# Two-layer hybrid block on one core: modulation groups moved between TensorE and VectorE, and the perceptron's products reordered

## The chip, the cores and the metric

One Trainium2 chip, one NeuronCore. The time of a kernel is the device time in microseconds of one execution of the whole program, and the median of several runs is what is compared. The engines are called PE (TensorE, matmuls; its weight loads are listed as PEld), DVE (VectorE), ACT (ScalarE), POOL (GpSimd) and SP (SyncE, which here only issues transfers). Each runs its own program in order, and they wait for one another by semaphores.

## The reference, cut to what matters

256 context tokens and 256 latent tokens of width 1024 pass two layers. All is f32.

```
for l in range(2):
    mod_lat = silu(c) @ w_ada[l] + b_ada[l]          # 6 x 1024 numbers for the latents
    mod_ctx = silu(c_ctx) @ w_ada[l] + b_ada[l]      # and 6 x 1024 for the context
    sh1, sc1, gt1, sh2, sc2, gt2 = split(mod, 6)
    p = (rms_norm(x, g_norm1) * (1 + sc1) + sh1) @ w_in[l]
    outs = four mixers of p (two attentions, a linear recurrence, a neighbourhood attention)
    x = x + gt1 * ((sum of gates_i * (outs_i @ w_branch_i)) @ w_out[l])
    x = x + gt2 * (square(relu((rms_norm(x, g_norm2) * (1 + sc2) + sh2) @ w_mlp1[l])) @ w_mlp2[l])
return rms_norm(x of the latents, g_final)
```

In the last layer the context's tokens are needed only up to the mixers, so of the context's modulation there only the first 2 x 1024 numbers (sh1, sc1) are used.

## The kernel before

Tokens lie along the free axis and channels along the partitions, so x is eight tiles of 128 x 512. Weights come as "panels" of 128 x 1024 (512 KB): eight blocks of 128 x 128 for TensorE. SP loads them in the order in which TensorE's program asks for them, through a ring of six slots (panel_ring). It loads panel n into the slot of panel n - 6 once TensorE has begun the panel that follows that one (panels_begun).

**Modulation.** The 6 x 1024 modulation numbers of a layer are made in 12 groups of 4 panels (stage_ada): 32 narrow matmuls with silu(c) as weights fill a row in PSUM, ACT copies it to ada_rows, TensorE transposes it, DVE adds the bias. One such group of a panel's 8 x 4 matmuls comes in four steps of 8 matmuls and a fifth step for the transpose. Groups 0 to 3 feed norm1, 4 and 5 the gate after the mixers, 6 to 9 norm2, 10 and 11 the gate after the perceptron (derive, in the changed kernel, makes the scales from them).

**Order.** Each stage is a generator per engine, and place(stage, n) appends n of its steps to a plan that all engines follow. So the order in each engine's program is set by hand, in layer(). In layer 0 the linear recurrence (stage_pair, "the scan" below, 455 to 960 us) is a chain of small matmuls with DVE and ACT between them. Its waits on TensorE are covered by "others", a list of gate and branch projections and of modulation groups, which fill() deals out evenly over the ticks of the four head pairs (24 ticks each, CORE_FILL). Before, 17 groups are in that list: 4 to 11 of layer 0 and 0 to 8 of layer 1.

**Seams.** After the output projection (stage_out) come the sums of squares over channels (token_sums, matmuls with ones), a root on ACT, a reciprocal on DVE, a spread over the partitions (norm_cols, TensorE), scaling on DVE (stage_scale) and modulation on ACT and DVE (stage_modulate); then the perceptron can start. The same stands between the perceptron and layer 1's norm1. Group 9 of layer 1 is dealt into the first of these seams, group 10 into the second (late_group), and group 11 into layer 1's own.

**Layer 0's perceptron** (stage_mlp7) uses Strassen's seven products. It runs 32 units of 7 products (m1 to m7) of 4 matmuls 128 x 256 each: units 0 to 15 are the up projection, 16 to 31 the down projection, where four units add into one pair of output tiles. A unit has two panels (w1, w2, each two blocks a11, a12 and a21, a22). POOL makes five sums of the blocks: sum_2 (for m2), sum_5 (for m5), two differences, written into the panels themselves, and a sum for m1. TensorE waits for them by the semaphore "weights", five counts a unit; POOL begins a unit when its two panels have landed and m1 of the unit two before is done. In the order m2, m5, m3, m7, m4, m6, m1 a panel counts as begun at m3 (w1) and m4 (w2). In the up projection DVE adds the products, squares and sums; in the down projection it has work only after every fourth unit.

Of the kernel before, what the change touches and what calls it, by code (L numbers as in the profile page):

```python
# [7 lines left out]
P = 128  # L8
D_MODEL, DEPTH = 1024, 2
# [29 lines left out]
ARENA = 41288  # L39
SLOTS = 6  # L40


VEC = {}
# [37 lines left out]
def _lay_panels(w_ada, w_in, w_branch, w_out, w_mlp1, w_mlp2):  # L81

    out = np.zeros((DEPTH, N_PANELS, P, KT, P), w_in.dtype)
    for l in range(DEPTH):
# [11 lines left out]
        cols(w_ada[l], 0, N_ADA)  # L96
# [154 lines left out]
def build(nc, x_t, c_cols, panels, vectors, small_b, small_c, bias_d, const_g, const_t, const_r, out_t):  # L251
# [148 lines left out]
    class Panels:  # L400


        def __init__(self):
            self.order = []

        def take(self, l, at):

            n = len(self.order)
            self.order.append((l, at))
# [4 lines left out]
    panels_begun = sem("panels_begun")  # L414
    early_in = [sem(f"early_in_{g}") for g in range(4)]
    early = carve(EARLY, 16, PANEL).rearrange("p n (k m) -> p n k m", k=KT)
    stream = Panels()

# [50 lines left out]

    c_in, small_in, x_in = sem("c_in"), sem("small_in"), [sem(f"x_in_{n}") for n in range(2)]  # L470
    mod_ready = sem("mod_ready")


    def stage_start():
        silu_done, c_tanh, padded = sem("silu_done"), sem("c_tanh"), sem("c_padded")
# [37 lines left out]
    def stage_ada(l, groups, rows=None, turned=None, late=False):  # L513
# [8 lines left out]
        def pe(e):  # L522
            for n, g in enumerate(groups):
                ps = rows.take(e, row_of(n))
                if l == 0 and g < 4:
                    four = [early[:, 4 * g + j, :, :] for j in range(4)]
                    e.wait_ge(early_in[g].h, 64)
                else:
# [5 lines left out]
                for k in range(KT):  # L534
                    for j, w in enumerate(four):
                        p = mm(ps[32 * j:32 * j + 32, :P], csil_wide[:, k, :], w[:, k, :], k == 0, k == KT - 1)
                        if (l or g >= 4) and ((k == 0 and j == 0) or (k == KT - 1 and j < 3)):
                            p.then_inc(panels_begun.h, 1)
# [16 lines left out]
        def dve(e):  # L555
            for n, g in enumerate(groups):
# [6 lines left out]
                if g in (3, 9):  # L563
                    a = g // 9
                    gain = vec[:, l, VEC["g2" if a else "g1"]:VEC["g2" if a else "g1"] + KT].unsqueeze(2).broadcast_to([P, KT, 2])
                    nc.vector.scalar_tensor_tensor(sc_h[:, l, a, :, :], mod[:, l, 8 + 24 * a:16 + 24 * a, :], 1.0, gain,
                                                   ALU.add, ALU.mult).then_inc(mod_ready.h, 1)
                    e.wait_ge(mod_ready.h, mod_ready.at(4 * l + (3 if a else 1)))
                if g == 5:
                    nc.vector.tensor_scalar(half_gate[:, l, :, :], mod[:, l, 16:24, :], 0.5, None, ALU.mult).then_inc(mod_ready.h, 1)  # L570
                    e.wait_ge(mod_ready.h, mod_ready.at(4 * l + 2))
                if g == 11:
                    nc.vector.tensor_copy(mod_last[:, l, :, :], mod[:, l, 40:48, :]).then_inc(mod_ready.h, 1)
                    e.wait_ge(mod_ready.h, mod_ready.at(4 * l + 4))
# [84 lines left out]
    def stage_modulate(name, l, which, tok, scaled, ready):  # L659

        def act(e):
            e.wait_ge(mod_ready.h, mod_ready.at(4 * l + (3 if which else 1)))
# [1151 lines left out]
    def stage_out(l, tok, y, summed, reloaded, scanned, acc):  # L1814
# [49 lines left out]
        def dve(e):  # L1864
            if reloaded is not None:
                e.wait_ge(reloaded.h, 16)
            e.wait_ge(mod_ready.h, mod_ready.at(4 * l + 2))
# [10 lines left out]
    def stage_mlp(l, tok, hid, relu, ready, acc):  # L1878
# [50 lines left out]
        def dve(e):  # L1929
# [6 lines left out]
            e.wait_ge(mod_ready.h, mod_ready.at(4 * l + 4))  # L1936
# [9 lines left out]
    def stage_mlp7(l, tok, at, ready, closed):  # L1946
# [4 lines left out]
        hid, hx, wx, cx, acc = (at[a] for a in ("hid7", "hx", "wx", "cx", "rstd"))  # L1951
        NU, ND = N_UP // 2, KT // 2
        inputs, weights, m1_done, hid_ready = (sem("mlp7_" + a, t) for a, t in (
            ("inputs", 5), ("weights", 10 * NU), ("m1_done", 2 * NU), ("hidden", NU)))
        m3_full, m4_full, m6_full, m3_copied, m67_copied, emptied = (sem("mlp7_" + a, NU + ND) for a in (
            "m3_full", "m4_full", "m6_full", "m3_copied", "m67_copied", "emptied"))
        residual_done, squared, added, sums_full = sem("mlp7_residual", ND), sem("out_squared", KT), sem("out_added", KT - 2), sem("norm_sums", 1)
        loaded = {}
# [12 lines left out]
        def m1_bank(v):  # L1971
            return psum[:, 6, 256 * (v % 2):256 * (v % 2) + half]
# [569 lines left out]
```

## Time and profile before

| | us |
|---|---|
| median of 3 runs | 2458.38 (2457.55 to 2458.41) |
| profiled execution | 2453.69 |
| its span | 2451.9 |
| PE busy | 2374.6 (97%) |
| DVE, ACT, POOL busy | 970.4, 599.8, 321.1 |
| mean granted TensorE clock | 0.993 of full |

The span is from the first to the last instruction of the profiled execution; its own time is 1.8 us longer. Of TensorE, "clock" is the granted clock as a share of full speed. Each matmul of the program is two MATMUL records in the trace.

### The profile page before, as it was taken

How to read it: one execution, taken by the hardware profiler on the slowest of the kernel's cores; microseconds unless marked ns; L12 is line 12 of the kernel's file. 1: busy time of each engine (PE TensorE's matmuls, PEld its weight loads, DVE VectorE, ACT ScalarE, POOL GpSimd, SP SyncE). 2: the span in 40 equal slices, each digit the busy share in tenths (PEclk: the TensorE clock that was granted, in tenths of full speed). 3: DMA queues.
4: the chain of work that ended last, by engine and by line, in shares of the span. 5: the costliest groups of instructions: out<-in, count | busy, mean ns of one | idle time of the engine just before them, and what ended most of it. 6: DMA issues, size and time to landing. Idle time of an engine off the chain costs nothing.

```text
span 2451.9 us, 50063 instructions
## 1 busy us (share of the span) xinstructions
PE 2374.6 (97%) x22472; PEld 1628.3 (66%) x22472; DVE 970.4 (40%) x1854; ACT 599.8 (24%) x1246; POOL 321.1 (13%) x247
## 2 busy tenths in 40 slices
PE   6999999999999999999999999999999999999998
PEld 3554564456555555447888887656667767788887
DVE  2552324244545442127773222532454666422101
ACT  3263323132222221001000002342333333211100
POOL 0000000000101000006666551010000110000000
PEclk9999999999999999999999999999999999999999
DMA  7201111233232335223222224212122122245453
GB/s 293 61 18 69 46 59 43 95 97 131 86 128 83 122 115 181 76 77 104 86 86 86 86 86 159 69 65 85 59 87 63 63 62 63 80 146 172 155 152 106
DMA packets 64404, 239.03 MB, mean 97 GB/s; under 512 B 7008, under 2 KB 8048, under 8 KB 63424
## 3 DMA queue, kind: packets, MB, share of 16 engines
q1 hardware_dynamic: 61824, 220.23, 27.8%
q0 software_dynamic: 2368, 15.61, 1.7%
q8 instruction: 178, 2.92, 0.5%
q14 instruction: 34, 0.28, 0.0%
HBM read 234.76 MB, written 1.05 MB: 96 GB/s over the span
## 4 chain that ended last, share of the span: by engine, by line
PE 94%; DVE 2%; issue 1%; ACT 1%; DMA 1%; SPq 1%; POOL 0%; DVEq 0%; ACTq 0%; POOLq 0%
PE psum L420 91%; PE psum L720 2%; DMA arena<-panels 1%; SPq L2504 0%; DVE arena L1169 0%; ACT arena L762 0%; DVE arena L1425 0%; DMA panel_ring<-panels 0%; ACT arena L772 0%; DVE arena L1736 0%; DVE arena L1442 0%; DVE arena L1440 0%; DVE arena L1703 0%; DVE softmax_stats L737 0%; DVE normed L647 0%
## 5 line engine op out<-in xcount | busy, mean ns | idle before, releaser
L420 PE MATMUL psum<-normed,panel_ring 128*128 128x256 f32 (+1 forms) x2880 | 971.2, 484 | 5.4 <-ACT normed L670 1.8
L420 PEld LDWEIGHTS psum<-normed,panel_ring 128*128 128x128 f32 x2880 | 530.8, 190 | 325.9 <-issue 272.9
L420 PE MATMUL psum<-arena 64*64 64x64 f32 (+6 forms) x14040 | 608.9, 252 | 23.3 <-issue 13.7
L420 PEld LDWEIGHTS psum<-arena 64*64 64x64 f32 (+3 forms) x14040 | 433.1, 139 | 247.5 <-issue 181.8
L420 PE MATMUL psum<-arena,panel_ring 128*128 128x256 f32 (+1 forms) x2048 | 550.4, 422 | 2.7 <-issue 2.7
L420 PEld LDWEIGHTS psum<-arena,panel_ring 128*128 128x128 f32 x2048 | 384.4, 190 | 128.5 <-issue 84.7
L737 DVE TENSOR_REDUCE softmax_stats<-psum 128x1 f32<-128x512 f32 (+1 forms) x144 | 83.6, 599 | 171.7 <-PE psum L420 170.4
L762 ACT ACTIVATE arena<-psum,softmax_stats 128x512 f32<-128x512 f32 (+1 forms) x144 | 87.7, 612 | 211.2 <-PE psum L720 102.5
L1169 DVE SCALAR_TENSOR_TENSOR arena<-arena,psum 128x512 f32<-128x512 f32 (+1 forms) x64 | 35.3, 552 | 141.1 <-PE psum L420 127.0
L1154 ACT ACTIVATE arena<-psum 128x512 f32<-128x512 f32 (+1 forms) x64 | 31.3, 490 | 221.2 <-PE psum L420 221.2
L2137 DVE TENSOR_TENSOR arena<-arena,psum 128x512 f32<-128x512 f32 x20 | 13.7, 686 | 172.3 <-PE psum L420 172.3
L1703 DVE COPY_PREDICATED arena<-arena,psum 128x256 f32<-128x256 uint32 x80 | 34.8, 493 | 116.0 <-PE psum L420 115.9
L1661 POOL COPY arena<-arena 128x512 f32<-128x512 f32 x16 | 19.7, 1261 | 463.8 <-PE psum L420 453.6
L2081 POOL TENSOR_TENSOR arena<-panel_ring 128x512 f32<-128x512 f32 x32 | 40.5, 1265 | 289.4 <-DMA panel_ring<-panels 153.9
L1668 POOL TENSOR_TENSOR arena<-arena 128x512 f32<-128x512 f32 x32 | 40.9, 1309 | 283.7 <-ACT arena L1626 283.7
L720 PEld LDWEIGHTS psum<-const_global,arena 128*128 128x128 f32 x480 | 52.6, 141 | 34.2 <-issue 31.2
L420 PEld LDWEIGHTS psum<-panel_ring,normed 128*128 128x128 f32 x640 | 72.6, 192 | 1.4 <-issue 1.3
L772 ACT ACTIVATE arena<-psum 128x512 f32<-128x512 f32 (+1 forms) x144 | 67.5, 526 | 24.5 <-PE psum L720 24.4
L420 PE MATMUL psum<-panel_ring,normed 128*128 128x128 f32 x640 | 73.2, 275 | 0.0
L2122 ACT ACTIVATE arena<-psum 128x512 f32<-128x512 f32 x20 | 11.9, 597 | 246.5 <-PE psum L420 246.5
L720 PE MATMUL psum<-const_global,arena 128*128 128x128 f32 x480 | 67.3, 279 | 0.0
L744 DVE TENSOR_SCALAR arena<-arena,softmax_stats 128x512 f32<-128x512 f32 (+1 forms) x144 | 63.9, 444 | 5.1
(194 smaller groups left out, 1811.8 us busy)
## 6 DMA issues: line engine op xcount, KB each, us to landing
panel_ring<-panels SPq DMA_DIRECT2D x398, 512.0 KB, 3.5
arena<-panels SPq DMA_DIRECT2D x16, 512.0 KB, 14.9
arena<-small_b POOLq DMA_DIRECT2D x2, 2176.0 KB, 9.7
arena<-bias_d POOLq DMA_DIRECT2D x2, 2048.0 KB, 9.8
arena<-x_t SPq DMA_DIRECT2D x2, 1024.0 KB, 7.3
arena<-x_t POOLq DMA_DIRECT2D x1, 2048.0 KB, 14.9
arena<-const_r POOLq DMA_DIRECT2D x2, 800.0 KB, 6.5
arena<-small_c POOLq DMA_DIRECT2D x2, 768.0 KB, 4.6
```

Of the source, the lines that this page charges most:

```text
L420: return nc.tensor.matmul(out, lhsT, rhs, start=start, stop=stop, skip_group_check=check)
L720: p = nc.tensor.transpose(psum[:, 2 + i, kt * P:(kt + 1) * P], prob[:, n % 2, i, kt * P:(kt + 1) * P], ident)
L737: nc.vector.tensor_reduce(stat[:, 0, n:n + 1], ps[:, :nk], AX.X, ALU.max, negate=True).then_inc(negmax_ready.h, 1)
L744: nc.vector.tensor_scalar(prob[:, (s - 1) % 2, i, :nk], prob[:, (s - 1) % 2, i, :nk], stat[:, 2, n % 8:n % 8 + 1], None, ALU.mult).then_in ...
L762: nc.scalar.activation(prob[:, s % 2, i, :nk], psum[:, i, :nk], ACT.Exp, bias=stat[:, 0, n % 8:n % 8 + 1], accum_out=stat[:, 1, n % 8:n % ...
L772: nc.scalar.activation(probT[:, g % 2, i, :nk // P, qt * P:(qt + 1) * P], psum[:, 2 + i, :nk].rearrange("p (a b) -> p a b", b=P), ACT.Copy ...
L1154: nc.scalar.activation(gate[:, g, :n], ps[:, :n], ACT.Tanh, scale=0.5).then_inc(turns.freed(gate_of(m)), 1)
L1169: nc.vector.scalar_tensor_tensor(dst, gate[:, g, :n], 1.0, ps[:, :n], ALU.add, ALU.mult).then_inc(turns.freed(prod_of(m)), 1)
L1661: p = nc.gpsimd.tensor_copy(X[:, d], eye.unsqueeze(1).broadcast_to([P, NCH, CHUNK]))
L1668: p = nc.gpsimd.tensor_tensor(piece, piece, consts[:, d * R_DIR:d * R_DIR + P].unsqueeze(1).broadcast_to([P, 4, P]), ALU.mult)
L1703: p = nc.vector.copy_predicated(X[:, d].rearrange("p c (b two w) -> p c b two w", two=2, w=w)[:, :, :, 1 - d, :], new(level(d, j), d, j).u ...
L2081: nc.gpsimd.tensor_tensor(w[:, 1], a21, a22, ALU.add).then_inc(weights.h, 1)
```

## The change

- Groups 0 to 9 of layer 1 leave TensorE. Their 40 panels are stored transposed (ROW_ADA: output channel on the partition, input along the free axis). DVE multiplies such a panel of 128 x 1024 with silu(c), spread over all partitions (c_wide), in one instruction that also sums the row (accum_out), for the context (s = 0) only where it is needed (j < 16), else for the latents alone. That is done in the down projection, units 16 to 25 with three panels each and 26 to 30 with two; the panels pass through the same ring of six slots. silu(c) over all partitions costs a transfer (c_rows), a Tanh on ACT and two instructions on DVE.
- Groups 10 and 11 of layer 0 leave the scan and go into the first seam, from panels loaded ahead into a free part of the arena (seam_panels). The scan keeps six groups, 4 to 9 of layer 0.
- In the first seam 24 of group 10's matmuls stand ahead of the sums; units 0 and 1 share m2 and m5 by tile, then do m6 of both first. In the second seam 8 of group 10's matmuls (layer 1) stand ahead of the sums, and the last output tiles take m1 straight from PSUM into the residual, in parts; the sums of the last two tiles are separate.
- In the perceptron m6 and m7 change places, m1 lies in bank 7, and POOL makes the differences in the other order.

```diff
-    def stage_ada(l, groups, rows=None, turned=None, late=False):
+    def stage_ada(l, groups, rows=None, turned=None, late=False, loadable=None):
...
+                elif is_seam(l, g):
+                    four = [seam_panels[:, 4 * (g - 10) + j] for j in range(4)]
+                    for j, w in enumerate(four):
+                        stream.take_ahead(l, P_ADA + 4 * g + j, w, early_in[g - 10])
+                    e.wait_ge(early_in[g - 10].h, 128)
...
             def load(u):
...
                 loaded[u] = (stream.take(l, first), stream.take(l, second))
+                rows[u] = [(j, stream.take(l + 1, P_ADA + j, True)) for j in rows_of(u)]
...
+            e.wait_ge(weights.h, weights.at(2))
+            for k in range(4):
+                ready.wait(e, k)
+                for u in range(2):
+                    mm(bank(u, 0)[:, half:], wx[:, u, 1, k, :], h[:, k, left], k == 0, k == 3, check=True)
+            yield
+            yield
...
+            e.wait_ge(added.h, added.at(KT - 3))
+            token_sums(6, h[:, 0, tok], n, True)
+            e.wait_ge(squared.h, squared.at(KT - 1))
+            token_sums(6, h[:, KT - 2, tok], n, False)
             e.wait_ge(squared.h, squared.at(KT))
             token_sums(6, h[:, KT - 1, tok], n, False).then_inc(sums_full.h, 1)
...
         def act(e):
+            e.wait_ge(c_in.h, 32)
+            nc.scalar.activation(c_squash, c_wide, ACT.Tanh, scale=0.5).then_inc(c_tanh.h, 1)
             nc.scalar.activation(norm_cols[:, 0:1], eps, ACT.Sqrt)
...
+            def modulation_rows(u):
+                for j, (w, slot_in, n_in) in rows[u]:
+                    of = slice(0, 2) if j < 16 else slice(1, 2)
+                    e.wait_ge(slot_in.h, n_in)
+                    for s in range(of.start, of.stop):
+                        p = nc.vector.scalar_tensor_tensor(junk.rearrange("p a t -> p (a t)"), w.rearrange("p k m -> p (k m)"), 1.0, c_wide[:, s, :], ALU.mult, ALU.mult,
+                                                           accum_out=mod[:, l + 1, j, s:s + 1])
+                        if s == 0:
+                            link(e, p)
+                    p.then_inc(rows_used.h, 1)
+                    e.wait_ge(rows_used.h, j + 1)
...
             for mp in range(ND):
-                yield from idle(27)
-                emptying(NU + mp)
+                for q in range(4):
+                    modulation_rows(NU + 4 * mp + q)
+                    if q < 3:
+                        yield from idle(7)
+                yield from idle(6)
...
-        modulation = [[a, g] for a, g in [(0, g) for g in range(4, 12)] + [(1, g) for g in range(9)]] if l == 0 else []
+        modulation = [[a, g] for a, g in [(0, g) for g in range(4, 10)]] if l == 0 else []
...
+        if l == 0:
+            seam_free.append(closed)
+            behind = [late_group(0, 10, 7), late_group(0, 11, 5)]
+        else:
+            behind = [late_group(1, 11, 7)]
+        place(stage, 8 * KT)
+        place(behind[0], 3 if l == 0 else 1)
         place(stage)
...
             stage, sums, loadable = stage_mlp7(l, tok, at, ready, closed, [late.parts["turned"] for late in behind])
-            place(stage, 14)
+            place(stage, 2)
...
         for late in behind:
             place(late)
...
                 if n >= SLOTS:
-
-                    eng.wait_ge(panels_begun.h, n - SLOTS + 2)
+                    before = [by_vector for _, _, by_vector in stream.order[:n - SLOTS + 1]]
+                    if before[-1]:
+                        eng.wait_ge(rows_used.h, sum(before))
+                    else:
+                        eng.wait_ge(panels_begun.h, len(before) - sum(before) + 1)
```

On PE, at the first seam, before: the last matmuls of the output projection (arena,panel_ring), the sums of squares (128x2), the late group (c_silu_wide), the spread (norm_cols), m2 and m5 of units 0 and 1 (normed,arena), then m3 (normed,panel_ring) and m7.

```order
L420 MATMUL psum<-arena,panel_ring 128x512 x72
L420 MATMUL psum<-const_global,arena 128x2 x4
L420 MATMUL psum<-const_global,normed 128x2 x4
L420 MATMUL psum<-panel_ring,c_silu_wide 32x128 x8
L420 MATMUL psum<-const_global,norm_cols 128x128 x4
L420 MATMUL psum<-panel_ring,c_silu_wide 32x128 x24
L420 MATMUL psum<-normed,arena 128x256 x16
L420 MATMUL psum<-normed,panel_ring 128x256 x4
L420 MATMUL psum<-arena,panel_ring 128x256 x4
```

And there in the changed kernel (line 430 is the same helper; ada_rows is the transpose of a group):

```order
L430 MATMUL psum<-arena,panel_ring 128x512 x72
L430 MATMUL psum<-arena,c_silu_wide 32x128 x24
L430 MATMUL psum<-const_global,arena 128x2 x4
L430 MATMUL psum<-const_global,normed 128x2 x4
L430 MATMUL psum<-arena,c_silu_wide 32x128 x8
L430 MATMUL psum<-const_global,norm_cols 128x128 x4
L430 MATMUL psum<-arena,c_silu_wide 32x128 x32
L430 MATMUL psum<-normed,arena 128x256 x8
L572 MATMUL psum<-const_global,ada_rows 128x128 x2
L430 MATMUL psum<-normed,arena 128x256 x8
L430 MATMUL psum<-arena,panel_ring 128x256 x8
```

Two groups stand where one stood, and both transposes now stand between m2 and m5 of the first two units; the one transpose of before stood behind unit 1.

On ACT, at the same place, in the changed kernel: the root (norm_cols), the modulation of the eight tiles (x13), then the Tanh of c_wide (128x2048) with its table, the table of the root again, and the copies of the two groups' rows, for which the transposes wait; then the first copy out of the products.

```order
L646 ACTIVATE norm_cols<-psum,const_global 128x8
L689 ACTIVATE normed<-normed,modulation,norm_scales 128x256 x13
L2186 ACT_TABLE_LOAD
L2186 ACTIVATE arena<-arena 128x2048
L2187 ACT_TABLE_LOAD
L2187 ACTIVATE norm_cols<-const_global 128x1
L579 ACTIVATE ada_rows<-psum 128x128 x2
L2194 ACTIVATE arena<-psum 128x512
```

Before, in the same place:

```order
L627 ACTIVATE norm_cols<-psum,const_global 128x8
L670 ACTIVATE normed<-normed,modulation,norm_scales 128x256 x13
L2115 ACTIVATE norm_cols<-const_global 128x1
L2122 ACTIVATE arena<-psum 128x512
L2124 ACTIVATE arena<-psum 128x2x256
```

There the first copy out of the products follows the modulation directly; now the Tanh, two table loads and the copies of the rows stand between.

On DVE, in the down projection, before: the end of unit 15 (2169), then the joining of units 16 to 19 (2137 to 2146), the residual (2174) and the adding of squares (2181).

```order
L2169 TENSOR_TENSOR arena<-arena 128x512
L2137 TENSOR_TENSOR arena<-arena,psum 128x512
L2143 TENSOR_TENSOR arena<-arena,psum 128x2x256
L2144 TENSOR_TENSOR arena<-arena,psum 128x2x256
L2146 TENSOR_TENSOR arena<-arena,psum 128x2x256
L2174 SCALAR_TENSOR_TENSOR arena<-arena,modulation 128x256 x4
L2181 TENSOR_TENSOR arena<-normed 128x512
```

Now, from the third of three like blocks of products (line 2273) and bias (2281) on: 2214 to 2257 are joining and residual, 2264 the adding of squares.

```order
L2273 SCALAR_TENSOR_TENSOR normed,modulation<-panel_ring,arena 128x1024 x8
L2281 TENSOR_TENSOR modulation<-modulation,vectors_sb 128x8
L2214 TENSOR_TENSOR arena<-arena,psum 128x512
L2257 SCALAR_TENSOR_TENSOR arena<-arena,modulation 128x256 x2
L2220 TENSOR_TENSOR arena<-arena,psum 128x2x256
L2221 TENSOR_TENSOR arena<-arena,psum 128x2x256
L2257 SCALAR_TENSOR_TENSOR arena<-arena,modulation 128x256 x2
L2257 SCALAR_TENSOR_TENSOR arena<-psum,modulation,arena 128x256 x2
L2264 TENSOR_TENSOR normed<-normed 128x512
```

24 products stand ahead of the first joining, where nothing stood; in all there are 56, six to each of units 16 to 20, four to unit 21, three to each of units 22 to 25 and two to each of 26 to 30.

## Rows read from the trace of the kernel before

**Rows 1.** The page, part 4: the chain that ended last, by engine.

```profile
PE 94%; DVE 2%; issue 1%; ACT 1%; DMA 1%; SPq 1%; POOL 0%; DVEq 0%; ACTq 0%; POOLq 0%
```

**Rows 2.** Busy time of each engine over the scan; stretch, its length, then us.

```profile
455.00:960.00 505.00, 484.55 (x8380) 282.36 (x8381) 229.22 (x445) 132.65 (x230) 30.99 (x28) 0.99 0.34 113
```

**Rows 3.** PE's groups by form in the scan: count, busy us, mean ns, idle before.

```profile
L420 PE MATMUL psum<-panel_ring,c_silu_wide 128*32 128x128 f32 x1088 | 37.4, 281 | 6.3 <-DVE arena L1169 6.0 <-issue 0.3
...
L545 PE MATMUL psum<-const_global,ada_rows 128*128 128x128 f32 x17 | 4.9, 287 | 0.6 <-ACT ada_rows L552 0.6
```

**Rows 4.** PE's waits in the scan: us in total, times, longest us.

```profile
PE psum L420 <- issue: 9.9, 9, 2.4
...
PE psum L420 <- ACT arena L1154: 1.7, 3, 0.6
...
PE psum L420 <- ACT arena L1386: 0.8, 3, 0.3
```

**Rows 5.** Timeline of the first seam: start, length (us), engine, line, what, [idle before].

```profile
1101.94 0.95 PE L420 MATMUL psum<-const_global,arena 128*128 128x2 f32 x8
...
1108.23 6.72 ACT L670 ACTIVATE normed<-normed,modulation,norm_scales 128x256 f32<-128x256 f32 x13 [3.14 <-DVE normed L649]
...
1115.90 7.13 PE L420 MATMUL psum<-normed,arena 128*128 128x256 f32 x24 [3.64 <-POOL arena L2081]
...
1140.25 2.11 PE L420 MATMUL psum<-normed,arena 128*128 128x256 f32 x9
```

**Rows 6.** ACT's groups by form in the scan.

```profile
L1386 ACT ACT_TABLE_LOAD x4 | 5.1, 1283 | 1.4 <-PE psum L420 1.3
...
L1395 ACT ACTIVATE arena<-arena,derived_vectors 128x1024 f32<-128x1024 f32 x4 | 5.0, 1242 | 0.1
```

**Rows 7.** Timeline of all engines where the up projection ends and the down projection begins.

```profile
1300.09 1.64 DVE L2167 TENSOR_TENSOR arena<-arena 128x512 f32<-128x512 f32 x1
...
1300.83 1.89 PE L420 MATMUL psum<-normed,panel_ring 128*128 128x256 f32 x8
1301.14 1.71 POOL L2089 TENSOR_TENSOR panel_ring<-panel_ring 128x512 f32<-128x512 f32 x1
...
1307.73 5.34 PE L420 MATMUL psum<-arena 128*128 128x256 f32 x24
...
1319.82 5.34 PE L420 MATMUL psum<-arena 128*128 128x256 f32 x24
1321.88 1.26 POOL L2081 TENSOR_TENSOR arena<-panel_ring 128x512 f32<-128x512 f32 x1 [3.85 <-PE psum L420]
...
1326.78 1.26 POOL L2091 TENSOR_TENSOR arena<-panel_ring 128x512 f32<-128x512 f32 x1
```

**Rows 8.** Timeline of SP alone, 1301 to 1302 us: one panel's issue.

```profile
1301.45 0.33 SPq L2510 DMA_DIRECT2D panel_ring<-panels  x1
```

**Rows 9.** The page, part 6: issues, KB each, median us from issue to landing.

```profile
panel_ring<-panels SPq DMA_DIRECT2D x398, 512.0 KB, 3.5
```

**Rows 10.** The same for 946 to 955 us, where four are issued within 1.75 us.

```profile
panel_ring<-panels SPq DMA_DIRECT2D x4, 512.0 KB, 5.4
```

**Rows 11.** Engines over 8 to 28 us; the last numbers: granted clock, DMA share, GB/s.

```profile
8.00:28.00 20.00, 10.01 (x177) 9.18 (x181) 8.19 (x28) 6.02 (x13) 0.00 (x0) 0.98 1.03 408
```

**Rows 12.** DVE's groups by form in the scan: a product of two SBUF tensors, 1024 wide.

```profile
L1448 DVE SCALAR_TENSOR_TENSOR arena<-arena 128x1024 f32<-128x1024 f32 x4 | 4.9, 1225 | 0.1
```

**Rows 13.** Timeline of the second seam.

```profile
1501.12 1.89 PE L420 MATMUL psum<-arena 128*128 128x256 f32 x8
...
1505.82 1.15 ACT L2128 ACTIVATE normed<-arena 128x512 f32<-128x512 f32 x2 [3.90 <-DVE arena L2174]
...
1507.23 1.87 PE L420 MATMUL psum<-const_global,arena 128*128 128x2 f32 x8 [4.22 <-DVE arena L2181]
...
1511.75 2.08 PE L420 MATMUL psum<-const_global,norm_cols 128*128 128x128 f32 x8
...
1515.96 8.94 PE L420 MATMUL psum<-normed,panel_ring 128*128 128x512 f32 x24
```

More of the change, by code:

```diff
@@ L95, in _lay_panels @@
         wi = w_in[l]
-        cols(w_ada[l], 0, N_ADA)
+        for j in range(N_ADA):
+            w = w_ada[l][:, j * P:(j + 1) * P]
+            put(w.T.reshape(P, KT, P) if l and j < ROW_ADA else _panel(w))
         cols(wi, OFF_C, N_C)
@@ L2007, in m5, with m3 @@
                 v, w = acc_of(u), wx[:, u % 2, 2]
-                ready_of = (lambda k: ready.wait(e, 4 + k)) if u == 0 else None
-                product(u, bank(v, 1)[:, :half], lambda k: w[:, k, :], 3, opens(u), ready_of)
-            def rest(u, at_weights):
-                v = acc_of(u)
-                (w1, _, _), (w2, _, _) = loaded[u]
-                e.wait_ge(weights.h, weights.at(at_weights))
+                product(u, bank(v, 1)[:, :half], lambda k: w[:, k, :], 3, opens(u))
+            def m3(u):
+                (w1, _, _), _ = loaded[u]
+                p = product(u, bank(acc_of(u), 0)[:, :half], lambda k: w1[:, k, :], 1, False, begins=True)
+                if closes(u):
+                    p.then_inc(m3_full.h, 1)
@@ new lines, in m1 @@
+            def m1(u):
+                v = acc_of(u)
+                if opens(u) and v:
+                    e.wait_ge(emptied.h, emptied.at(v))
+                product(u, m1_bank(v), lambda k: wx[:, u % 2, 0, k, :], 4, opens(u)).then_inc(m1_done.h, 1)
+            for u in range(2):
+                load(u)
+            e.wait_ge(weights.h, weights.at(2))
+            for k in range(4):
+                ready.wait(e, k)
+                for u in range(2):
+                    mm(bank(u, 0)[:, half:], wx[:, u, 1, k, :], h[:, k, left], k == 0, k == 3, check=True)
@@ new lines, in pe @@
+            yield
+            yield
+            e.wait_ge(weights.h, weights.at(4))
+            for k in range(4):
+                ready.wait(e, 4 + k)
+                for u in range(2):
+                    mm(bank(u, 1)[:, :half], wx[:, u, 2, k, :], h[:, 4 + k, right], k == 0, k == 3, check=True)
+            yield
+            yield
+            e.wait_ge(inputs.h, inputs.at(1))
+            for u in range(2):
+                e.wait_ge(weights.h, weights.at(5 + u))
+                if u == 1:
+                    for freed, n_freed in turned:
+                        e.wait_ge(freed.h, freed.at(n_freed))
+                m6(u, True)
+                yield
@@ L2015, in rest @@
+            for u in range(2):
+                e.wait_ge(weights.h, weights.at(8 + 2 * u))
                 if u == 0:
                     e.wait_ge(inputs.h, inputs.at(3))
-                p = product(u, bank(v, 0)[:, :half], lambda k: w1[:, k, :], 1, False, begins=True)
-                if closes(u):
-                    p.then_inc(m3_full.h, 1)
+                m3(u)
                 yield
-                product(u, bank(v, 2)[:, :half], lambda k: w1[:, 4 + k, :], 6, opens(u))
+                m7(u, False).then_inc(m67_full.h, 1)
@@ L2428, in layer @@
         place(norm)
-        for stage in behind:
-            place(stage, 4 - stage.placed)
+        for late in behind:
+            place(late, 4 - late.placed)
         norm = stage_modulate(f"norm2_{l}", l, 1, tok, scaled, ready)
@@ L2433, in layer @@
         if l == 0:
-            stage, sums, loadable = stage_mlp7(l, tok, at, ready, closed)
-            place(stage, 14)
+            stage, sums, loadable = stage_mlp7(l, tok, at, ready, closed, [late.parts["turned"] for late in behind])
+            place(stage, 2)
         else:
@@ L2454, in layer @@
         return ready, loadable, behind
-    behind = []
+    behind, seam_free = [], []
     for l in range(DEPTH):
```

246 lines of the change are left out of this document (149 added, 97 removed).

## The prediction

> **What bounds the kernel now.** First the chain that ended last: TensorE holds 94% of it [rows 1]. So the time is TensorE's program plus its waits, and an edit counts by what it takes from or adds to that program, or by a wait that it opens or closes there. Then the stages one by one, since the change moves work between three of them: the scan, the two seams at the perceptron's ends, and the down projection. In the scan TensorE is busy 484.55 of 505 us, so 20.4 us are waits [rows 2]. In the down projection it never waits: the same product stands at 1307.73 and at 1319.82, 12.09 us for the 56 records of a unit [rows 7]. At the seams it waits 4.2 us and 3.6 us at a time [rows 5, 13].
>
> **The scan: 11 of 17 groups leave.** 17 groups take 37.4 us in narrow matmuls and 4.9 us in transposes, 2.49 us each [rows 3]. Eleven are 27.4 us. They also wait 6.9 us of their own, mostly for DVE to free the two turn banks [rows 3]; other work comes to that bank in their place, so I count nothing. Against the gain: these matmuls cover the scan's waits. 27.4 us over 4 x 24 ticks is 0.29 us less cover a tick. Fifteen waits are open today already behind ACT and "issue" [rows 4], and each of them grows by that: 4.4 us. Waits that are covered today with less than 0.3 us to spare would open too; I see few. So **-23.0 us**. Best: nothing opens and 11/17 of the 6.9 us go as well, -32. Worst: three times as many waits open, -14.
>
> **The first seam: one more group, but a new wait.** Before, from the end of the output projection (1101.94) to unit 2 (1140.25) is 38.3 us [rows 5]. In the change 24 matmuls of group 10 fill the wait for the last squares, and POOL's sums are ready, since the ring holds the perceptron's panels instead of a group's; the 3.6 us wait for POOL goes [rows 5]. What is late next is ACT. Its modulation ends at 1108.23 + 6.72 = 1114.95 [rows 5]. Behind it now stand a table load (1.28), the Tanh over 2048 columns, a second load (1.28) and two copies, and TensorE's transposes, which stand between m2 and m5, wait for the copies. A 1024-wide activation takes 1.24 us [rows 6], so I take 2.0 us for 2048 and 0.55 us for the copies: they end at 1120.1. TensorE has done m2 by about 1113 and waits 7 us. Then: two transposes 0.6; m5 of both units, 3.45 us at the pace of the 1.73 us a product in the down projection (12.09 / 7) [rows 7], and some 1.9 us on top, since the 24 records after the wait of before took 7.13 us and not 5.2 [rows 5]; m6 of both 3.45; eight more products 13.8. Unit 2 then starts at 1143.3: **+3 us**, with the second group inside. If the Tanh delays nothing, -4; if the clock stays low longer, +6.
>
> **The up projection.** DVE gets two instructions over 2048 columns at unit 2, some 4 us; DVE's joining for unit 2 is then late. What waits for it is m1 of unit 3, five products (8.6 us) after that unit's start. The order of m6 and m7 changes nothing that waits. **0**; 1.5 us if that cover fails.
>
> **The down projection: the ring and the shared port.** Nothing is taken from TensorE here, so there can be no gain; the question is what 56 products and 40 panels on the old ring cost.
>
> *The ring.* A unit with three row panels takes five slots of six. The order is w1, w2, R1, R2, R3 of a unit. R1 goes into the slot of w2 of the unit before, free when m3 of this unit has begun; w2 of the next unit goes into the slot of this unit's w1, free when m4 has begun. From the begin of a product to SP's issue is 0.62 us (1300.83 to 1301.45) [rows 7, 8]. So R1, R2, R3 and the next w1 are issued from 3.45 + 0.62 = 4.07 us of the unit on, w2 at 7.5 us. One panel alone lands 3.5 us after its issue [rows 9]. Panels in a burst land one behind the other: four within 1.75 us have a median of 5.4 us [rows 10], and at 408 GB/s, the rate with all transfer engines busy [rows 11], 512 KB take 1.28 us. The fifth lands at 4.07 + 3.5 + 4 x 1.28 = 12.7 us. POOL waits for both panels, then makes sum_2 in 1.26 us [rows 7]; m2 of the next unit can start at 14.1 us and not at 12.09. Before, with two panels a unit and six slots, w2 was asked for two units earlier. **+2.0 us a unit.**
>
> *The port.* DVE and POOL do not work side by side on SBUF operands. A 512-wide DVE sum that began 1.05 us before a POOL sum took 1.64 us, and the POOL sum, begun while it still ran, took 1.71 us and not 1.26; one holds the other up until it is done [rows 7]. In units 16 to 20 DVE has six products. One of 1024 columns takes 1.22 us [rows 12], six 7.3 us and their waits. They can start when R1 lands (7.6 us) and are not done before 15 us; POOL starts at 12.8 us, so two of them stand between its first sums, 1.1 us each, one of them ahead of sum_2. That makes 15.2 us: **+3.1 us** for these units, and for unit 21, which takes over the backlog. Together: units 17 to 21 5 x 3.1, 22 to 25 4 x 2.0, the first and the last (16, 26) some 0.8 each: **+25 us**. From below: the queue does not hold up the fifth panel, which lands 3.5 us after its own issue (11.0 us); m2 starts at 12.4, +0.3 a unit, and the port adds 1.1 for five: +9. From above: the first of a burst lands a little later too (+0.6 for each of ten units): +31.
>
> For an instruction that also sums its row the trace has no price; 1.22 us is the nearest row [rows 12], a product of two SBUF tensors of the same width without the sum.
>
> **The second seam.** m1 of unit 31 ends at 1503.0, the first panel of norm1 starts at 1515.96 [rows 13]: 12.9 us. Before, everything hangs in a row: joining, four residuals, two squares (1.15), an add, sums of two kinds (1.87 each, at a low clock) and the spread (2.08). Now the residuals without m1 are done ahead, and after m1 come two residuals, a 256-wide square each, and 8 records for the last sum. Squares done at +2.7, sums at +4.2, root, reciprocal and spread at +6, first tile at +7.5: -5.4 at best; part of it rests on a clock that stays high, so **-5 us** (-3 to -6).
>
> The loads for layer 1 wait for the joining as before, and layer 1's own seam only moves 8 matmuls from one wait to another: 0.
>
> **Sum.** -23 + 3 + 0 + 25 - 5 = 0. The profiled execution took 2453.7 us; the median of the runs shown is 4.7 us higher, 2458.4. I forecast 2458 us, no change: what the scan and the second seam win, the ring takes back.
>
> **Rivals.**
>
> *A: the ring does not bind.* Transfers overlap well enough that only w2's own 3.5 us count, +9 as worked out. For it: the DMA engines are idle for most of a unit today. Against it: bursts in the trace do land in a row [rows 10, 11]. Then -23 + 3 + 9 - 5 = -16: **2442 us**.
>
> *B: the product with a sum runs at half rate.* Then one takes twice 1.22 us less what it pays once at its start, about 2.3 us, and six with POOL's five sums hold the port 6 x 2.3 + 5 x 1.26 = 20.1 us in a unit of 12.09: +8 us for units 16 to 20, some +4 for 21 to 25 and 1 for the rest, +62 instead of +25. It decides from about 1.5 us a product on. For it: no row prices the sum. Against: the same product without it takes 1.2 ns a column [rows 12]. **2495 us**, slower. The Trainium skill (Vector Engine (DVE) Microarchitecture Reference, section 7, "Points that are easy to get wrong") says that such an instruction with two SBUF sources that are not bf16 has half the throughput, because both read ports are taken and none is left for the accumulator. For products without the sum these rows disagree with it; for those with it no run here shows it.
>
> *C: the scan needed its cover.* If the chain of recurrence sets more of the scan than its open waits show, only half of the 27.4 us comes back: +10 on the sum, **2468 us**. Against: only 20.4 of 505 us are waits today [rows 2]; for it: the deal is even, so all ticks lose.
>
> *D: the change wins in the scan in full* (-32) with the rest as forecast: **2449 us**.
>
> **How the numbers follow.** 0.2% of the time, 4.9 us, is about what a measurement of this kernel can tell from no change. Chances: forecast 0.45 (its own range 2449 to 2468: of it 0.07 faster, 0.28 within 0.2%, 0.10 slower), A 0.20, B 0.14, C 0.15, D 0.06. Faster 0.07 + 0.20 + 0.06 = 0.33, same 0.28, slower 0.39. The range takes in A, with 6 us below it for a scan that gains more there, C and D, and the ring's upper bound together with C (2474) and with the seam's (2477); it leaves out B and the far ends: 2436 to 2480.
>
> **What the profile after would show.** Units 17 to 25 of the down projection 14 to 15.5 us apart, with TensorE waiting for POOL's first sum and POOL for a panel; 12.1 from unit 27 on. A product about 1.2 to 1.4 us (2.3 is B). A wait of some 7 us at 1113 on ACT's copies, with two table loads ahead of it. The narrow matmuls of the scan fall from 37.4 to about 13 us. Waits there grow from 20 to some 22 us (over 30 is C). About 7.5 us from the last m1 to norm1's first panel. If units stay at 12.1 us, the ring's step is wrong, and the kernel is faster.

## The result and the profile after

The changed kernel takes 2464.73 us in the median of 20 runs (2458.23 to 2469.11), the kernel before in the same rounds 2458.15 us: ratio 1.0024, 95% interval 1.0016 to 1.0031, so 4 to 8 us slower. The profiled execution took 2461.27 us, its span is 2459.5 us, 7.6 us more than that of before.

By place (profiled executions; the begin of the same PE rows in both):

| stretch | before, us | after, us | difference | forecast |
|---|---|---|---|---|
| scan and branches: 455.7 to the last block of the output projection | 584.4 | 546.0 | -38.4 | -23 |
| that block to unit 2's m2 (first seam) | 100.1 | 102.9 | +2.8 | +3 |
| unit 2's m2 to unit 31's m1 (up and down projection) | 360.9 | 403.2 | +42.3 | +25 |
| unit 31's m1 to norm1's first panel (second seam) | 14.8 | 12.2 | -2.6 | -5 |
| norm1 of layer 1 to the end | 935.9 | 939.6 | +3.7 | 0 |

The small sum is made of two terms, both much larger than forecast.

**The scan.** Over the same 505 us as in [rows 2], PE of the changed kernel is busy 12 us longer, with wider matmuls and 607 instructions fewer (same columns):

```profile
455.00:960.00 505.00, 496.57 (x7773) 277.47 (x7774) 232.15 (x443) 134.81 (x226) 32.44 (x29) 1.00 0.24 82
```

So some 8 us of waits are left where 20.4 were. (The scan ends 38 us earlier, so the window now takes in 38 us of what follows; PE is busy 37.18 of those.) PE's waits there, in total, times, longest:

```profile
PE psum L430 <- issue: 2.8, 4, 1.1
PE psum L430 <- DVE arena L1188: 2.7, 1, 2.7
```

In [rows 4] "issue" stood with 9.9 us in 9 waits. The narrow matmuls, by form, fell from the 37.4 us of [rows 3] to 13.2, as forecast:

```profile
L430 PE MATMUL psum<-panel_ring,c_silu_wide 128*32 128x128 f32 x384 | 13.2, 276 | 2.7 <-DVE arena L1188 2.7
```

**The first seam.** Timeline of PE and ACT:

```profile
1072.10 3.72 PE L430 MATMUL psum<-normed,arena 128*128 128x256 f32 x16
...
1076.68 1.28 ACT L2186 ACT_TABLE_LOAD   x1
...
1077.97 1.91 ACT L2186 ACTIVATE arena<-arena 128x2048 f32<-128x2048 f32 x1
...
1079.90 1.28 ACT L2187 ACT_TABLE_LOAD   x1
...
1081.30 0.43 ACT L579 ACTIVATE ada_rows<-psum 128x128 f32<-128x128 f32 x2
...
1081.62 0.71 PE L572 MATMUL psum<-const_global,ada_rows 128*128 128x128 f32 x2 [5.79 <-ACT ada_rows L579]
...
1082.12 5.27 PE L430 MATMUL psum<-normed,arena 128*128 128x256 f32 x16
```

This is the forecast wait, link by link: table, Tanh, table, copies, transposes. PE stands 5.8 us, and the m5 behind it takes 5.27 us where m2 took 3.72, at a lower clock (granted 0.50 from 1082.1 to 1085.4 us).

**The down projection.** One round of the ring, from one m2 to the next (PE, POOL, SP and DVE; POOL's L2139 is sum_2, DVE's L2273 a product):

```profile
1366.26 1.26 POOL L2139 TENSOR_TENSOR arena<-panel_ring 128x512 f32<-128x512 f32 x1 [9.43 <-issue]
...
1367.58 5.41 PE L430 MATMUL psum<-arena 128*128 128x256 f32 x16 [2.53 <-POOL arena L2139]
...
1372.82 7.07 PE L430 MATMUL psum<-arena,panel_ring 128*128 128x256 f32 x32
1373.45 3.78 SPq L2641 DMA_DIRECT2D panel_ring<-panels  x5
1377.07 1.22 DVE L2273 SCALAR_TENSOR_TENSOR normed<-panel_ring,arena 128x1024 f32<-128x1024 f32 x1 [10.88 <-DMA panel_ring<-panels]
...
1383.98 1.26 POOL L2139 TENSOR_TENSOR arena<-panel_ring 128x512 f32<-128x512 f32 x1 [11.57 <-issue]
...
1385.30 1.18 PE L430 MATMUL psum<-arena 128*128 128x256 f32 x3 [3.68 <-POOL arena L2139]
```

Nothing is asked for until m3 begins at 1372.8; then five panels go out in 3.8 us, and POOL's sum_2, which needs the last of them, begins 10.5 us after the first issue. The round is 17.7 us, where [rows 7] have 12.09. It is the loop of the forecast, with two of its parts longer: m2 and m5 together take 5.24 us and not 3.45, and the burst up to 10.5 us and not 8.6. This round has the longest burst: in units 17 to 25 POOL's sum_2 begins 8.7 to 10.5 us after the first issue, 9.3 in the mean. The pair of m2 and m5 takes 5.2 us in units 19 to 25, 4.0 in unit 18 and 3.6 in units 17 and 26. Panels of that burst, KB, median us from issue to landing:

```profile
panel_ring<-panels SPq DMA_DIRECT2D x5, 512.0 KB, 6.7
```

Over units 18 to 25 (between the m1 of units 17 and 25; the stretch, its length, then PE busy; the last three numbers are granted clock, DMA share and GB/s):

```profile
1297.09:1430.91 133.82, 110.85 (x449) 92.78 (x448) 68.14 (x106) 5.45 (x12) 57.45 (x40) 0.91 0.42 157
```

Eight units of 12.09 are 96.7 us. 133.8 - 110.9 = 23.0 us are waits, and PE's own work takes 110.9 - 96.7 = 14.1 us longer, at a granted clock of 0.91, a mean over stretches at 2.4 and at 1.2 GHz. PE's waits in the whole down projection:

```profile
PE psum L430 <- POOL arena L2139: 26.0, 11, 3.7
PE psum L430 <- POOL arena L2143: 0.8, 3, 0.3
```

So of the 42.3 us, 26.8 are waits and the rest, 15.5, slower matmuls. A product with its sum takes 1.22 us by itself and 1.33 in the mean, and a second instruction reads the sum:

```profile
L2273 DVE SCALAR_TENSOR_TENSOR normed<-panel_ring,arena 128x1024 f32<-128x1024 f32 x55 | 73.1, 1330 | 113.0 <-DMA panel_ring<-panels 111.5
...
L2273 DVE DVE_READ_ACCUMULATOR normed<-panel_ring,arena 128x1 f32 x55 | 4.4, 81 | 0.0
```

DVE waits 111.5 us for panels there: it is the ring that holds it up, not the other way round.

### The profile page after: what moved, and what is told of

Its sections match the earlier page's. It is cut to its first block and busy times, and to the rows that moved or that the text cites. A ratio compares the mean times of both kernels' runs of the same rounds, so it can differ in the third digit from the quotient of the medians.

```text
span 2459.5 us, 48892 instructions
## 1 busy us (share of the span) xinstructions
PE 2372.0 (96%) x21830; PEld 1619.6 (66%) x21830; DVE 1036.8 (42%) x1971; ACT 602.8 (25%) x1247; POOL 327.4 (13%) x248
## 5 line engine op out<-in xcount | busy, mean ns | idle before, releaser
L430 PE MATMUL psum<-arena 64*64 64x64 f32 (+6 forms) x14040 | 624.7, 253 | 45.6 <-POOL arena L2139 26.0
L430 PEld LDWEIGHTS psum<-arena 64*64 64x64 f32 (+3 forms) x14040 | 439.9, 140 | 285.4 <-issue 187.6
L2273 DVE SCALAR_TENSOR_TENSOR normed<-panel_ring,arena 128x1024 f32<-128x1024 f32 x56 | 74.4, 1328 | 113.0 <-DMA panel_ring<-panels 111.5
L2139 POOL TENSOR_TENSOR arena<-panel_ring 128x512 f32<-128x512 f32 x32 | 44.3, 1386 | 324.5 <-DMA panel_ring<-panels 131.6
L1722 DVE COPY_PREDICATED arena<-arena,psum 128x256 f32<-128x256 uint32 x80 | 34.9, 493 | 99.5 <-PE psum L430 99.3
```

Of the source, the lines that this page charges most:

```text
L430: return nc.tensor.matmul(out, lhsT, rhs, start=start, stop=stop, skip_group_check=check)
L1722: p = nc.vector.copy_predicated(X[:, d].rearrange("p c (b two w) -> p c b two w", two=2, w=w)[:, :, :, 1 - d, :], new(level(d, j), d, j).u ...
L2139: nc.gpsimd.tensor_tensor(w[:, 1], a21, a22, ALU.add).then_inc(weights.h, 1)
L2273: p = nc.vector.scalar_tensor_tensor(junk.rearrange("p a t -> p (a t)"), w.rearrange("p k m -> p (k m)"), 1.0, c_wide[:, s, :], ALU.mult, ...
```

## The experiments

"The changed kernel" below is the one above. Each ratio is to the kernel before, with its 95% interval.

### The down projection: ring or port?

Panels without products:

```diff
-    p = nc.vector.scalar_tensor_tensor(junk..., w..., 1.0, c_wide[:, s, :], ALU.mult, ALU.mult,
-                                       accum_out=mod[:, l + 1, j, s:s + 1])
+    p = nc.vector.tensor_copy(mod[:, l + 1, j, s:s + 1], w[:, 0, 0:1])
```

> The 40 row panels still pass through the ring, but of each product only one column is copied (layer 1's modulation is then not the reference's). Theory R (the ring: the fifth panel of a unit is late, and the wait lets TensorE's clock fall, which lengthens the loop): units 17 to 25 stay 15.5 to 17 us apart and the time stays at 2455 to 2463 us. Theory P (the port: DVE's products hold up POOL's sums): units go back to 12.1 us, about 2422 us.

2457.04 us, ratio 0.9998 (0.9989 to 1.0007). Units 18 to 25 stay 14.3 to 18.0 us apart; units 2 to 31 take 400.9 us, against 403.2 with the products. PE's rows there:

```profile
1329.78 1.89 PE L430 MATMUL psum<-arena 128*128 128x256 f32 x8
1335.05 5.38 PE L430 MATMUL psum<-arena 128*128 128x256 f32 x16 [3.38 <-POOL arena L2139]
```

With DVE out of the way the same wait and the same slow pair stand there: theory R. The products are not free all the same. The ratios, 1.0024 with them and 0.9998 without, lie 6 us apart, and the two intervals do not meet. In the profiles the waits of units 17 to 21, most of them with six products, are 12.0 us with them and 9.3 without, those of units 22 to 25 11.6 and 11.8; and POOL's 15 sums for m2 take 3.0 us more in all with them. So 2 to 6 of the 42 us are the port's.

Products without panels (paced by m1 of the unit before, on c_wide itself):

```diff
-    rows[u] = [(j, stream.take(l + 1, P_ADA + j, True)) for j in rows_of(u)]
+    rows[u] = rows_of(u)
...
-    p = nc.vector.scalar_tensor_tensor(junk..., w..., 1.0, c_wide[:, s, :], ...
+    p = nc.vector.scalar_tensor_tensor(junk..., c_wide[:, 1 - s, :], 1.0, c_wide[:, s, :], ...
```

> DVE makes all 56 products, from the begin of each unit, but on a tile that is already in SBUF; no row panel is loaded (layer 1's modulation is then not the reference's). Theory R: units back to 12.1 to 12.6 us, 2421 to 2428 us. Theory P: units 16 to 21 stay at 14 us or more and POOL's sums take about 2.2 us each; 2445 us or more.

2425.70 us, ratio 0.9870 (0.9856 to 0.9885). All units but one are 12.1 or 12.2 us apart; one wait is left, m1 of unit 20 for the joining of the group before, which stands behind the products on DVE. PE's waits, then a group of POOL's sums and DVE's products by form:

```profile
PE psum L430 <- DVE arena L2257: 3.6, 1, 3.6
```

```profile
L2143 POOL TENSOR_TENSOR arena<-panel_ring 128x512 f32<-128x512 f32 x10 | 20.5, 2049 | 0.0
...
L2274 DVE SCALAR_TENSOR_TENSOR normed<-arena 128x1024 f32<-128x1024 f32 x56 | 103.0, 1840 | 25.8 <-PE psum L430 24.1
```

The port is there to see: POOL's sums take 2.05 us and not 1.26, products 1.84 and not 1.22. But PE does not wait for it in this run: theory R again, and the part of theory P that expected longer sums is right, without its price.

Slots of their own for weights and rows:

```diff
+    # weights from unit 16 on: slots 0 to 3, w2's free when m1 of its unit is done; rows: 4, 5 and h[:, 4:6]
+    loaded[u] = (stream.take(l, first, range(4)), stream.take(l, second, range(4), (m1_done.h, m1_done.at(u + 1))))
+    rows[u] = [(j, stream.take(l + 1, P_ADA + j, (4, 5, 6) if j < 30 else (4, 5), (rows_used.h, j + 1))) for j in rows_of(u)]
```

> The whole computation. From unit 16 on the weights have four slots of their own and the rows the other two and a third in the normed tile, so neither waits for the other's slot. Theory R: units 21 to 30 at 12.1 us; units 16 to 20, whose six products and POOL's five sums need 13.6 us of the port, at 12.1 to 13.9; 2422 to 2433 us. Theory P: units stay at 15 us or more, 2450 us or more.

2429.61 us, ratio 0.9891 (0.9878 to 0.9903). All but three units are 12.1 us apart; units 2 to 31 take 370.6 us, 9.7 over before. Where six products stand in a unit, DVE and POOL take turns (timeline):

```profile
1339.69 2.17 DVE L2289 SCALAR_TENSOR_TENSOR normed<-normed,arena 128x1024 f32<-128x1024 f32 x1
1340.74 2.24 POOL L2167 TENSOR_TENSOR panel_ring<-panel_ring 128x512 f32<-128x512 f32 x1
...
1341.90 2.16 DVE L2289 SCALAR_TENSOR_TENSOR normed<-panel_ring,arena 128x1024 f32<-128x1024 f32 x1
1342.94 2.25 POOL L2163 TENSOR_TENSOR panel_ring<-panel_ring 128x512 f32<-128x512 f32 x1
...
1357.40 6.35 PE L441 MATMUL psum<-arena 128*128 128x256 f32 x16 [4.50 <-POOL arena L2155]
```

One product and one sum come round in 2.2 us. The Trainium skill (SBUF — State Buffer, section "SBUF: two separate sides") says that the pair of ports that the two share is held for a whole instruction; these rows agree. The one long wait of 4.5 us is for POOL's sum_2, which waited for a weight panel; theory R had units 21 to 30 all at 12.1 us, and here unit 22 comes 18.4 us after unit 21.

An even deal, four products to a unit, with the Tanh moved as in the next section:

```diff
-    # rows_of, in words: three panels in units 16 to 25, two in 26 to 30
+    # rows_of, in words: two panels (two products each) in units 16 to 23, four (one product each) in 24 to 29
```

> The whole computation: the split ring, the Tanh behind the copies of the rows, and DVE's products dealt out evenly, four to a unit (two panels of two products in units 16 to 23, four of one in units 24 to 29), so that products and POOL's sums together need 11.3 us of the port in a unit of 12.1. Theory: the 11 us of waits left in the down projection with the split ring and the 6 us of the first seam go, and nothing else changes: 2408 to 2418 us. Rival: the joining behind every fourth unit, 7 us of DVE's time, still comes too late beside the products, and 2420 us or more remain.

2422.47 us, ratio 0.9856 (0.9838 to 0.9875): the first seam's 6 us came, the 9.7 us of the down projection stayed (370.5 us). That theory of mine fell: the waits that were left (1.8, 0.7 and 3.8 us) were not the port's. Its rival named the joining, which the next run does not bear out either.

Rows on another queue, the rest as in the even deal:

```diff
+    for j, (place, slot_in, _, behind) in rows.get(u, ()):      # ACT, ahead of the unit's steps
+        e.wait_ge(*behind)
+        e.dma_start(place, panels[l + 1, P_ADA + j]...).then_inc(slot_in.h, 16)
```

> The whole computation: as the even deal, but ACT issues the row panels on its own queue, so that SP carries the weights alone and a row that waits for its slot holds up no weights. Theory Q (the 9.7 us that are left in the down projection are weights that stood behind rows on SP's queue): all units at 12.1 to 12.3 us, 2409 to 2416 us. Rival: the rows' transfers or the joining hold up the weights' landing or m1 all the same, units of 15 us stay, 2419 to 2425 us.

2416.98 us, ratio 0.9836 (0.9820 to 0.9852), 1 us above what was expected. PE waits nowhere in the down projection, with DVE and POOL each busy three quarters of the time (PE, PEld, DVE, ACT, POOL busy; granted clock, DMA share, GB/s):

```profile
1300.00:1400.00 100.00, 100.00 (x465) 88.04 (x464) 74.20 (x89) 5.23 (x12) 73.04 (x42) 1.00 0.57 187
```

Units 2 to 31 take 361.2 us; before, 360.9. So the rest was weights that stood behind rows on SP's queue: with the even deal alone SP waited there for a row's slot, which DVE's product frees (SP's waits from 1370 to 1390 us in that run, where PE waits 1.8 us):

```profile
SPq L2653 <- DVE normed L2290: 15.9, 7, 6.1
```

This is the fastest version. Whether the two queues would do without the even deal was not run.

### The first seam

The Tanh behind the copies:

```diff
+    yield from idle(2)                      # ACT: behind the copies of the two groups' rows
     e.wait_ge(c_in.h, 32)
     nc.scalar.activation(c_squash, c_wide, ACT.Tanh, scale=0.5)
```

> The whole computation. ACT makes the Tanh of c_wide after the copies of the two groups' rows and not ahead of them. If ACT's copies are what TensorE waits for between m2 and m5 (5.8 us, and 1.8 us more for m5 at a lower clock): those two go nearly whole, 4 to 7 us less than the changed kernel, 2457 to 2461 us. Rival: the last modulated tiles or DVE's sums of them are late next, and less than 2 us come back.

2457.69 us, ratio 1.0006 (0.9991 to 1.0020). The seam takes 96.8 us and not 102.9, 6.0 us less; PE's and ACT's rows:

```profile
1085.85 0.41 ACT L579 ACTIVATE ada_rows<-psum 128x128 f32<-128x128 f32 x2
...
1086.16 0.55 PE L572 MATMUL psum<-const_global,ada_rows 128*128 128x128 f32 x2 [1.49 <-ACT ada_rows L579]
...
1086.54 3.68 PE L430 MATMUL psum<-normed,arena 128*128 128x256 f32 x16
```

Only 1.5 us of the wait is left, for the last modulated tiles on ACT, and m5 runs at the higher clock (granted 1.00). The down projection, the same as in the changed kernel, takes 407.1 us in this profile and 403.2 in the other.

### The scan

Why did eleven groups, 27.4 us of matmuls and transposes, give 38 us back? First the scatter:

> The kernel before, unchanged, for a second profile of its scan. If the scan of one program varies between executions by as much as in the four profiles of the changed scan (546.0 to 553.2 us up to the output projection), this one lies within 8 us of 584.4 us; 2457 us in the median.

2459.18 us, ratio 1.0004 (0.9994 to 1.0014). Its scan takes 590.8 us (584.4 in the first profile). The scan as changed, in the seven profiles of the changed kernel and its variants above, takes 546.0 to 555.8 us. So one pair of profiles is good to some 10 us, and the comparison of times decides.

The groups without their loads, without most of their matmuls, without both, and left out:

```diff
 # without loads (moved: one of the eleven groups)
+                elif moved(g):
+                    four = [ident_4] * 4
...
 # few matmuls (few: one of the eleven groups)
-                    for j, w in enumerate(four):
+                    for j, w in enumerate(() if few and 0 < k < KT - 1 else four):
...
 # left out
-    modulation = [[a, g] for a, g in [(0, g) for g in range(4, 12)] + [(1, g) for g in range(9)]]
+    modulation = [[a, g] for a, g in [(0, g) for g in range(4, 10)]]
```

> The kernel before, but the eleven groups that leave the scan in the change are multiplied with the identity matrix, and their 44 panels are not loaded (the modulation made from them is not the reference's). The matmuls and the order are those of before. Theory L (the groups' waits come from their panel loads): the scan's waits fall from 20 to about 9 us and the time by 8 to 12 us, 2446 to 2450 us. Theory N (they come from the narrow matmuls themselves, which take instructions and turn banks faster than these come): the time stays, 2455 to 2461 us.

> The kernel before, but the eleven groups do 8 of their 32 matmuls each (their modulation is then not the reference's); panels, copies and transposes stay. 18.2 us of narrow matmuls go. The forecast's way of counting (their cover is missed): -16 or less, 2442 us or more. Theory N: their waits go with them, -22 to -28, 2430 to 2436 us. Theory L: about -18, 2440 us.

> The kernel before with both edits on the eleven groups: 8 of 32 matmuls each, and these with the identity matrix, no panel loaded (the modulation made from them is not the reference's). If the two costs add: -9 and -13 to -15 us, 2433 to 2436 us. If the waits that the loads cause are only covered by the matmuls: -18 us or less, 2440 us or more.

> The kernel before without the eleven groups: no panels, matmuls, copies or transposes of them (their modulation is the bias alone and not the reference's); the rest of the scan is dealt out as in the change. By the forecast: -23 us, 2435 us. If the loads cost the scan some 9 us beside the matmuls' own 27.4 us: -34 to -39 us, 2419 to 2424 us.

| groups | time, us | ratio | change, us |
|---|---|---|---|
| without loads | 2448.27 | 0.9967 (0.9955 to 0.9979) | -8.1 (-11.1 to -5.2) |
| 8 of 32 matmuls | 2444.81 | 0.9939 (0.9916 to 0.9962) | -15.0 (-20.6 to -9.3) |
| both | 2436.85 | 0.9914 (0.9897 to 0.9930) | -21.1 (-25.3 to -17.2) |
| left out | 2420.84 | 0.9843 (0.9829 to 0.9858) | -38.6 (-42.0 to -34.9) |

(Changes are the ratio times the 2457.6 or 2458.5 us of before in the same rounds.) The last row is the scan's gain by itself: -38.6 us, not -23. Loads and matmuls add: 8.1 and 15.0 against 21.1 for both. Taking 18.2 us of matmuls out gives some 15 back, so a part of their cover is missed, as the forecast held, though the interval also holds all of it. The 8 us of the loads the forecast did not have. PE's waits in the scan, first in the second profile of before:

```profile
PE psum L420 <- issue: 9.6, 8, 2.1
PE psum L420 <- DVE arena L1169: 5.3, 4, 2.6
```

then without loads:

```profile
PE psum L420 <- DVE arena L1174: 6.0, 5, 2.6
PE psum L420 <- issue: 4.0, 4, 1.2
```

and left out:

```profile
PE psum L420 <- issue: 3.7, 4, 2.0
PE psum L420 <- DVE arena L1191: 1.1, 2, 0.6
```

5.6 us of "issue" go with the loads, 4.2 us of waits for the turn banks only with the groups. All waits together, from PE's busy time over 505 us without loads, with both edits, and left out:

```profile
455.00:960.00 505.00, 490.24 (x8396) 284.70 (x8396) 231.70 (x449) 134.52 (x232) 31.00 (x28) 0.99 0.23 75
455.00:960.00 505.00, 488.97 (x7915) 276.92 (x7916) 234.32 (x453) 137.12 (x236) 31.22 (x28) 0.99 0.23 77
455.00:960.00 505.00, 496.22 (x7768) 277.10 (x7769) 234.51 (x457) 135.29 (x226) 31.56 (x28) 1.00 0.24 80
```

They are 14.8, 16.0 and 8.8 us, where before has 20.4. Theory L had the time of the first run right (8 to 12 us) and the waits wrong (9 us were to be left). Theory N, by which that time stays and the few matmuls give back 22 us or more, fell.

The waits on "issue" have a mark in common. In the profiles of the two kernels, the second profile of before and these four runs there are 32 of half a microsecond or more between 455 and 940 us, and every one ends 2.2 to 3.1 us after a transfer of 16 KB of instructions began; of any moments about one in eight would. One of the longest, in the first profile of before, and the transfer, which began at 909.8 us:

```profile
912.33 0.30 PE L420 MATMUL psum<-arena 64*64 64x32 f32 x4 [2.21 <-issue]
```

```profile
q8 instruction: 1, 0.02, 3.8%
```

So they look like waits for instructions. How panel loads make them longer is not shown. The panel loads of the scan, times, KB, median us to landing, before (second profile) and without loads:

```profile
panel_ring<-panels SPq DMA_DIRECT2D x97, 512.0 KB, 4.5
```

```profile
panel_ring<-panels SPq DMA_DIRECT2D x62, 512.0 KB, 3.7
```

From "both" to "left out" there are 17.5 us more: 6.1 of the last matmuls (a quarter of 24.2), 3.2 of transposes (11 x 0.287) and 7.2 of waits (16.0 to 8.8), most of them at the turn banks. That is 16.5.

## Why the prediction was wrong

The forecast was a sum of zero, and 4 to 8 us slower came. What is measured adds up to -38.6 + 2.8 + 42.3 - 4.1 = +2.4 us; the rest up to +5.9 is not settled and lies within the scatter of layer 1, which takes 935.9 and 937.4 us in the two profiles of before and 936.0 to 940.6 in those of the changed kernel and its variants, and of the down projection (403.2 and 407.1 us in two profiles, though it is the same there).

- **The ring, the step that failed most: "+2.0 us a unit" and "+3.1 us", +25 in all.** The mechanism, its loop and its place were right. The step that failed is that the loop held only the wait: these waits of 2 to 4 us let TensorE's clock fall (0.91 over units 18 to 25), so that m2 and m5 take 5.2 us and not 3.45 in units 19 to 25, inside the loop. That is the 15.5 us that the sum did not have. The waits themselves came out at 26.8 us for 25, in part by luck: the ring alone makes 24.8 (the run without products) and not some 19.6 (nine units at 2.0 and two at 0.8), for a burst takes 9.3 us in the mean and not 8.6, and the port makes 2.0 in these profiles and not 5.5. The price of the slower clock was counted at the first seam, in [rows 5], and not here. The term measured +42.3 us, above its own upper bound of +31.
- **The port in it: "1.1 us" for each of five units, 5.5 in all.** DVE's products and POOL's sums hold each other up, as said, and most in the units with six products. It is worth 2.3 us by the two profiles (400.9 us without products, 403.2 with them) and some 6 by the times.
- **The scan: "-23.0 us", best -32.** Measured -38.6. The sum of matmuls and transposes was right; "each of them grows by that: 4.4 us" turned out the wrong sign for the whole, since waits fell from 20.4 to 8.8 us. "I count nothing" for the turn banks was wrong by 4 us, and the groups' loads, which I did not cost, by 8.
- **The first seam: +3.** +2.8, with the wait that was foretold (5.8 us for 7).
- **The up projection: 0.** As forecast; units 12.09 us apart.
- **The second seam: -5.** From unit 31's m1 to norm1 it takes 14.4 to 15.4 us in six profiles with the old seam and 9.6 to 12.2 in seven with the new, -4.1 in the mean. The changed kernel's own, 12.2, is the longest: its sums and its spread run at the lower of the two clocks, 1.2 GHz, as the forecast's reserve had it (granted clock 0.50 in the third number from the end):

```profile
1515.00:1518.00 3.00, 3.00 (x26) 2.50 (x25) 0.20 (x1) 0.27 (x1) 0.00 (x0) 0.50 1.09 457
```

- **Rival A** (the ring does not bind) fell by the panels without products. **Rival B** (half rate) fell: 1.22 us for a product, 0.08 for the reading of the sum. Here the measurement differs from the section of the Trainium skill that the prediction cites (Vector Engine (DVE) Microarchitecture Reference, section 7): two f32 sources in SBUF with an accumulated sum take as long as the same product without it in [rows 12]. **Rival C** had the wrong sign, and **D** was nearest in the scan, though -32 was still too little.

That the time lay inside the range is the work of two errors, of 16 us in the scan and 17 in the down projection, that cancel, and no merit of the steps.

## What to carry to other kernels

- Where a stage that ran without a wait gets one in every round, price the wait and also the slower work behind it, and put both into the loop: 27 us of waits cost 42.
- Before loads of another rhythm go through a ring and a queue that the bounding engine lives on, give them slots and a queue of their own: here that, with the even deal, turned +42 us into 0, and with the Tanh moved the kernel went from 0.24% slower to 1.6% faster.
- What leaves a stage takes its loads and its waits along: price all three, not the matmuls alone.

## What the runs showed of the hardware that was not expected

- DVE's product over 1024 columns and POOL's sum over 512, 1.22 and 1.26 us alone, come round in 2.2 us when they take turns, a little less than their sum, and the profile shows each as 2.2 us long, the time that it waits for the other taken in.
- Panel loads in a stage that is not short of transfer time (a share of 0.34) cost it 8 us, 5.6 of them as waits of TensorE that no semaphore explains. All such waits of half a microsecond or more in the scan (32 in seven profiles) end 2.2 to 3.1 us after a 16 KB transfer of instructions began; that panel loads hold these transfers up is not shown.
